# Last results in wider transfers on two queues, and attention masks that read PSUM directly

**Trace summary.** One profiled execution on the slowest core, in us unless ns is written; L12 is line 12 of the kernel. 1 busy time (PEld: TensorE's weight loads), 2 busy tenths in 40 slices (PEclk: granted clock), 3 DMA queues, 4 the chain that ended last, 5 costly groups with the idle time before them and its releaser, 6 DMA issues.

```text
span 1206.8 us, 17812 instructions; the slowest of 8 cores (1205.2 to 1206.8 us)
## 1 busy us (share of the span) xinstructions
PE 1184.2 (98%) x6457; PEld 588.4 (49%) x6457; DVE 533.2 (44%) x911; ACT 427.6 (35%) x569; POOL 189.2 (16%) x216
## 2 busy tenths in 40 slices
PE   6999999999999999999999999999999999999997
PEld 4566666655444444444444444444444444444444
DVE  3422332244447753365643377632757412332235
ACT  3311011224365432557233655324573222103114
POOL 0010000000102421034300014311143000000000
PEclk8999999999999999999999999999999999999999
DMA  8599333432543439544445443376334244744643
GB/s 177 104 174 193 71 55 69 84 66 53 93 76 67 73 53 142 102 71 79 77 82 87 73 84 64 70 119 110 69 68 81 46 84 86 125 78 89 115 78 140
DMA packets 36644, 109.46 MB, mean 91 GB/s; under 512 B 4048, under 2 KB 10704, under 8 KB 36560
## 3 DMA queue, kind: packets, MB, share of 16 engines
q0 software_dynamic: 23504, 90.55, 44.7%
q1 hardware_dynamic: 12912, 17.74, 5.0%
q10 hardware_dynamic: 144, 0.03, 0.0%
HBM read 190.45 MB, written 8.39 MB: 165 GB/s over the span
## 4 chain that ended last, share of the span: by engine, by line
PE 91%; DVE 3%; DMA 2%; ACT 2%; issue 1%; POOL 0%; SPq 0%; DVEq 0%; ACTq 0%; POOLq 0%
PE psf L610 25%; PE psf L614 25%; PE psf L634 23%; PE psm L817 4%; PE psm L728 2%; PE psm L751 2%; PE psm L662 2%; PE psm L740 2%; DVE pc_sb L1089 1%; DMA x_sb<-xT 1%; DMA wf_sb<-wdn 1%; PE ps_s L765 1%; PE psm L780 1%; PE psm L792 1%; PE psm L713 1%
## 5 line engine op out<-in xcount | busy, mean ns | idle before, releaser
L610 PE MATMUL psf<-h_sb,wf_sb 128*128 128x512 bf16 (+1 forms) x1464 | 324.3, 364 | 0.0
L614 PE MATMUL psf<-h_sb,wf_sb 128*128 128x512 bf16 (+1 forms) x1464 | 324.1, 364 | 0.0
L634 PE MATMUL psf<-a_sb,wf_sb 128*128 128x512 bf16 (+2 forms) x1606 | 313.5, 353 | 0.4 <-DMA wf_sb<-wdn 0.4
L1003 DVE TENSOR_TENSOR a_sb<-silu_sb,psf 128x512 bf16<-128x512 bf16 (+1 forms) x198 | 127.2, 642 | 411.4 <-PE psf L614 314.3
L886 ACT ACTIVATE silu_sb<-psf 128x512 bf16<-128x512 f32 (+1 forms) x198 | 111.0, 561 | 339.5 <-PE psf L610 332.1
L634 PEld LDWEIGHTS psf<-a_sb,wf_sb 128*128 128x128 bf16 x1606 | 153.5, 98 | 148.3 <-issue 1.7
L614 PEld LDWEIGHTS psf<-h_sb,wf_sb 128*128 128x128 bf16 x1464 | 143.3, 98 | 150.9
L610 PEld LDWEIGHTS psf<-h_sb,wf_sb 128*128 128x128 bf16 x1464 | 140.3, 98 | 143.7 <-issue 3.0
L1012 DVE SCALAR_TENSOR_TENSOR x_sb<-psf,x_sb 128x512 f32<-128x512 f32 (+2 forms) x152 | 91.1, 604 | 157.5 <-PE psf L634 157.1
L505 POOL DMA_DIRECT2D wf_sb<-wup x84 | 45.2, 539 | 513.5 <-PE psf L614 315.6
L861 ACT ACTIVATE sq_sb<-x_sb 128x2048 bf16<-128x2048 f32 x26 | 49.5, 1905 | 143.4 <-PE psm L662 104.3
(11 more groups left out here) (100 smaller groups left out, 816.4 us busy)
## 6 DMA issues: line engine op xcount, KB each, us to landing
wf_sb<-wup POOLq DMA_DIRECT2D x84, 512.0 KB, 6.3
wf_sb<-wdn POOLq DMA_DIRECT2D x31, 704.0 KB, 7.6
wm_sb<-win POOLq DMA_DIRECT2D x24, 512.0 KB, 7.7
wm_sb<-wout POOLq DMA_DIRECT2D x16, 512.0 KB, 6.3
outT<-x_sb SPq DMA_DIRECT2D x24, 256.0 KB, 3.3
x_sb<-xT SPq DMA_DIRECT2D x2, 2048.0 KB, 23.2
x_sb<-xT SPq DMA_DIRECT2D x8, 384.0 KB, 12.2
wm_sb<-wup POOLq DMA_DIRECT2D x4, 512.0 KB, 7.8
```

Of the source, the lines that this page charges most:

```text
L610: m = pe.h.matmul(pg[:, 0:n], w[:, 0, d, :], h_sb[:, d, c0:c0 + n], start=d == 0, stop=d == 7)
L614: m = pe.h.matmul(pu[:, 0:n], w[:, 1, d, :], h_sb[:, d, c0:c0 + n], start=d == 0, stop=d == 7)
L634: m = pe.h.matmul(po[:, 0:n], w[:, l, k * 128:(k + 1) * 128], a_sb[:, l, c0:c0 + n], start=l == 0, stop=l == 10)
L1003: dve.h.tensor_tensor(a_sb[:, lf % 11, c0:c0 + n], silu_sb[:, g % 2, 0:n], BANK["up", g][:, 0:n], ALU.mult).then_inc(d_a, 1)
```

**Old kernel.**

| What | Value |
|---|---|
| time, median of 3 runs | 1208.75 us (1208.51 to 1208.76) |
| profiled execution: time and span | 1208.38 us, 1206.8 us |
| TensorE (PE) busy | 1184.2 us, 98% |
| VectorE (DVE), ScalarE (ACT), GpSimd (POOL) busy | 533.2, 427.6, 189.2 us |
| ScalarE's copies of the transposed weights (L942) | 16 of 1.02 us |
| results of the last tiles, issue to landing, median | 256 KB 2.5 us, 192 KB 2.5 us, 64 KB 1.9 us |
| VectorE product 128x512 with one f32 operand in PSUM (L1003) | 0.687 us |
| the same engine, f32 from SBUF, 128x512 (L1104) | 0.819 us |

**Computes.**

```python
x = x + 0.5 * swiglu(rmsnorm(x, g1), gate1, up1, down1)
q, k, v, zg = split(rmsnorm(x, gm) @ w_in + b_in)
scores = einsum(q, band(k)) / 8          # 128 queries against 256 keys, window of 128, sinks in the sum
p = exp(scores - m) / (sum(exp(scores - m)) + exp(sink - m))
y_attn = einsum(p, band(v))              # 8 query heads, 2 key heads
y_gmlp = u * (tril(w_s) @ layernorm(vv) + b_s)
x = x + concat(rmsnorm(y_attn), rmsnorm(y_gmlp)) @ w_out + b_out
x = x + 0.5 * swiglu(rmsnorm(x, g2), gate2, up2, down2)
return rmsnorm(x, gF)
```

**Modification.** The last tile's results leave two rows to a transfer for 3a, on SyncE's queue as before, and four rows to a transfer for 3b, on ScalarE's queue. All other tiles keep one row to a transfer. ScalarE's copy of the transposed weights is left out: VectorE's two masks read the bank in PSUM, which is free again after the second of them.

```diff
-    a_lrs, a_ex, a_pt, a_y = [semaphore(n) for n in ("a_lrs", "a_ex", "a_pt", "a_y")]
+    a_lrs, a_ex, a_y = [semaphore(n) for n in ("a_lrs", "a_ex", "a_y")]
...
+    oTv = outT_d.rearrange("(c p) t -> p c t", p=128)
+
+    def result(eng, key, d, m):
+        e0, n = TILE[key[1]]
+        eng.h.dma_start(out=oTv[:, d:d + m, e0 - 128:e0 - 128 + n],
+                        in_=x_sb[:, d:d + m, e0 - 128:e0 - 128 + n]).then_inc(o_out, 16)
...  program_sp
-                e0, n = TILE[key[1]]
-                for d in range(8):
-                    sp.wait_ge(*AP_DONE[key][d])
-                    sp.h.dma_start(out=outT_d[d * 128:(d + 1) * 128, e0 - 128:e0 - 128 + n],
-                                   in_=x_sb[:, d, e0 - 128:e0 - 128 + n]).then_inc(o_out, 16)
+                m = 4 if key[1] == "3b" else 2 if key[1] == "3a" else 1
+                for d in range(0, 8, m):
+                    if key[1] != "3b":
+                        sp.wait_ge(*AP_DONE[key][d + m - 1])
+                        result(sp, key, d, m)
                     outs += 1
...  program_pe, turned
-            free[b] = (a_pt, n + 1)
+            free[b] = (d_mk, 2 * n + 2)
...  program_act
-        def turned(step):
-            n = step[1]
-            act.wait_ge(p_t, n + 1)
-            if n:
-                act.wait_ge(p_pv, n)
-            act.h.activation(pc_sb[:, 1, :, :].rearrange("p h q -> p (h q)"), BANK["t", n].bitcast(BF16),
-                             AF.Copy).then_inc(a_pt, 1)
...
+        for d in range(0, 8, 4):
+            act.wait_ge(*AP_DONE["nf", "3b"][d + 3])
+            result(act, ("nf", "3b"), d, 4)
...  program_dve, masked
-            dve.wait_ge(a_pt, n + 1)
+            dve.wait_ge(p_t, n + 1)
+            if n:
+                dve.wait_ge(p_pv, n)
+            pt = BANK["t", n].bitcast(BF16).rearrange("p (h q) -> p h q", h=8)
             for kb in range(2):
-                dve.h.tensor_tensor(pc_sb[:, kb, :, :], pc_sb[:, 1, :, :],
-                                    tri_sb[:, 1 - kb, :].unsqueeze(1).to_broadcast([128, 8, 128]),
+                dve.h.tensor_tensor(pc_sb[:, kb, :, :], pt, tri_sb[:, 1 - kb, :].unsqueeze(1).to_broadcast([128, 8, 128]),
                                     ALU.mult).then_inc(d_mk, 1)
```

More of the change, by code:

```diff
@@ L950, in weighted @@
                              AF.Copy).then_inc(a_y, 1)
-        do = {"sq": sq, "rs": rs, "up": up, "k": k, "q": q, "z": z, "u": u, "ln": ln, "X": exps, "T": turned,
-              "PV": weighted}
+        do = {"sq": sq, "rs": rs, "up": up, "k": k, "q": q, "z": z, "u": u, "ln": ln, "X": exps, "PV": weighted}
         act.h.dma_start(out=cvec_sb[:, :], in_=cvec_d).then_inc(c_cvec, 16)
```

**Forecast.** The prediction took TensorE to bound the kernel, busy for 1184.2 of 1206.8 us. From 1208.75 us it took 1.2 us at the end and 1.9 us of mask waits, giving 1205.7; with some lost, 1206.0 us, between 1204.8 and 1209.2 us.

**Outcome.** The edit hardly moved the run time (-0.29%).

The changed kernel takes 1204.99 us (median of 8 runs, 1204.53 to 1205.94), the kernel before 1208.70 us. The ratio is 0.9971, with a 95% interval of 0.9963 to 0.9980: 2.4 to 4.5 us less. The profiled execution took 1204.96 us, with a span of 1203.1 us on its slowest core, core 6.

A forecast was written before the change was run, and what follows sets the result against it.

The forecast's parts named there:

- TensorE to set the time: Whole kernel: TensorE busy 1184.2 of 1206.8 us, so gains only at the end and where it waits for masks.
- TensorE's four waits for the masks: Masks slowed while GpSimd computes: TensorE waited four times, 1.9 us in all, expected to go.
- the sum: Whole kernel: 1208.75 - 1.2 - 1.9 = 1205.7 us; some of it lost, so 1206.0 us.
- a mask to read PSUM as quickly as SBUF: VectorE's masks: products with one PSUM operand keep their time; two masks of 0.68 us just fit before the norm.
- The strongest case against: Masks about 1.3 us, norm 1.1 us late at four places, more waits: about 1211 us; slower by over 0.2%: 0.07.
- The price of holding the bank longer: Transposes' bank held until both masks are done; next norm takes it, its matmuls 1.5 us after the masks start.
- ScalarE's copies to be on no path that TensorE waits for: ScalarE's 16 copies of the transposed weights: TensorE waits on no path with them; no gain in the sum.
- the gain at the end: Last transfers: the last starts just after 1203.1 us, needs 2.5 us, ends near 1205.6 us, 1.2 us earlier.
- the two terms of the forecast: The end of the program, 1.2 us, and TensorE's waits for the masks, 1.9 us.

**Why the prediction was right, and where a term was off.**

The forecast was 1206.0 us, between 1204.8 and 1209.2 us; the kernel took 1204.99 us, near the lower bound.

**The main cause.** The kernel became 3.5 us faster (0.9971 of the time before, 0.9963 to 0.9980) mainly because VectorE's masks no longer slow down beside GpSimd's products. Before, both operands of a mask lay in SBUF; a mask took 0.68 us alone and up to 2.86 us while GpSimd computed, and TensorE waited for the masks at four places. With one operand read from PSUM all 32 masks take 0.68 us, also beside the first of GpSimd's two products; the second begins only when they are done. What shows it: in the kernel before, with GpSimd's products merely held back until the masks were done, all masks took 0.68 us and the time fell to 0.9977 (0.9969 to 0.9986), 2.7 us less. With the new masks and the old stores it fell to 0.9981 (0.9972 to 0.9990).

The Trainium skill, page "SBUF — State Buffer", section "Who interferes with whom", says that a VectorE instruction with two SBUF inputs contends with a GpSimd instruction that reads SBUF, and that one with at most one SBUF input, outside the two-port modes, does not. The traces agree: 5.63 us for two masks beside GpSimd with both inputs in SBUF, 1.28 us with one in PSUM.

**The forecast took TensorE to set the time, so that only its waits can be gained: right.** Between the first and the last transposes of the attention its matmuls came 2.9 us closer together.

**It put TensorE's four waits for the masks at 1.9 us: right in kind, too small.** The view of waits counts from the modelled end of the matmul before. Four of these matmuls take 0.62 us when nothing holds them and two take 0.41 us, so the second pair would have started 0.2 us before that end. Matched matmul by matmul, the four places gave 2.59 us. Another 0.35 us came at one set of transposes, which the sum did not have; it was missing when ScalarE's copy was put back. TensorE waits there for GpSimd's normalized weights, 1.0 to 1.1 us at two places with the copy and at most 0.7 us without it; how the copy holds them up is not shown.

**It expected a mask to read PSUM as quickly as SBUF: right.** It took 681 ns at the median, where it took 684 ns from SBUF. The strongest case against, masks of 1.3 us and norms that wait 1.1 us for their bank, did not come up. The price of holding the bank longer was 0.04 to 0.05 us at each of four norms.

**It took ScalarE's copies to be on no path that TensorE waits for: right in the sum.** With all 16 copies put back, and the masks made to wait for them, the kernel still took 0.9975 (0.9964 to 0.9985) of the time before. Leaving them out gained the 0.35 us at the transposes and lost 0.28 us at one norm after the attention, where TensorE waits for ScalarE: 0.4 us on every core of the four profiles with the copy, 0.7 us on every core of the three without. Why stays open.

**It put the gain at the end at 1.2 us: the mis-sized term.** It was right that the last transfer could be issued 1.7 us sooner after the last product. But the term took 2.5 us for the landing of 256 KB, from one median of one profile, and let the span end with the landing, where every profile shows another 0.3 us. From issue until SyncE saw it, the last transfer took 1.7 to 1.8 us on the eight cores with 64 KB before, and 2.3 to 3.4 us with 256 KB. So the last product came 3.75 us ahead of the end before (median of the eight cores) and 3.6 us in the changed kernel's profile; in the three other profiles with wide transfers it was 2.9, 3.0 and 3.2 us. The kernel before with the wide transfers alone had a ratio of 0.9995 (0.9986 to 1.0004). They are worth 0.1 to 0.8 us by the profiles, and by the times no more than unclear. ScalarE's queue is not the reason: with all transfers on SyncE's queue the last one again took 2.3 to 3.4 us. The wide transfers ahead of it were still under way: from the last issue on, the DMA moved 0.51 to 0.60 MB on the cores with wide transfers and 0.18 to 0.19 MB before. In the changed kernel's profile the two cores where the last one took 2.3 and 2.6 us had 0.52 MB to move, at about 260 GB/s until the last packet, the six with 3.2 to 3.4 us had 0.55 to 0.60 MB, at 186 to 214 GB/s. Why the rate differs stays open.

**The sum.** The two errors went against each other. The attention gave 2.9 us, of which 0.28 us were lost at the later norm, so 2.6 us instead of 1.9 us; the end gave 0.1 to 0.8 us instead of 1.2 us. Together that is 2.7 to 3.4 us, where the two terms of the forecast made 3.1 us: that the total came out so close was in part luck. The spans of the two slowest cores differ by 3.7 us, and 1.6 us of that is no work of the change: before any mask, where both kernels do the same, the slowest core of the changed kernel was already that much earlier (its transposes began at 363.8 us; in the kernel before they began at 365.4 us on the slowest core and between 364.2 and 365.4 us on all eight). After the attention it lost 0.9 us again, with the 0.28 us among them.

**What to carry to other kernels.**

When VectorE's instruction has a minimum far below its maximum, look at what GpSimd does at that time before counting its mean: here moving one operand to PSUM, or holding GpSimd's products back until the masks were done, gave the same gain within the intervals. When a wait view is turned into a gain, set the same matmuls of both traces beside each other: a wait counted from a pipelined matmul's modelled end is short by the overlap. A wider last transfer saves issue time and lands later; only the difference is gained, and to size it one needs the landing time on several cores.

**What was not expected of the hardware.**

A product of bf16 with one operand in PSUM (128x1024) took 681 ns, no more than from SBUF, 684 ns; the f32 PSUM product of half that size took 687 ns. The Trainium skill, page "VectorE: DVE Perf Modes", section "The perf-mode tier table", puts a tensor_tensor with any PSUM operand at the single rate. This case's bf16 masks ran at twice the rate per element of the f32 product, so here the measurement decides.

GpSimd was held up as well, but far less: its last product of a block took 2.62 to 2.65 us at the six places where it ran beside the masks before, and 2.35 to 2.37 us at the same places in the changed kernel, where the masks were over when it began.

The landing of 256 KB spread from 2.3 to 3.4 us over the cores of one execution, while that of 64 KB before stayed within 0.1 us (1.68 to 1.77 us); in the two other profiles with 64 KB it reached 1.9 and 2.0 us.
